# The copies of the sample's caches issued on ACT's queue in the first projection instead of on SP's in the time mixing

### Which function is being tuned?

```python
def even_mix(x, shift_prev, s0, conv_prev, w_in, w_out, rw, conv_w):
    p = x @ w_in
    pA, zA, pB, zB = jnp.split(p, [...], axis=-1)
    yA, shift_new, s_new = rwkv7_mix(pA, shift_prev, s0, *rw)
    yB, conv_new = short_conv_mix(pB, conv_prev, conv_w)
    y = jnp.concatenate([yA * jax.nn.silu(zA), yB * jax.nn.silu(zB)], axis=-1) @ w_out
    return y, shift_new, s_new, conv_new

# layer 1, sample group, window of W rows (W = 128, 512, 2048), T = 8 new rows
kcat = jnp.concatenate([kv_buf[:, :, 0], k], axis=1)
vcat = jnp.concatenate([kv_buf[:, :, 1], v], axis=1)
...
new_buf = jnp.stack([kcat, vcat], axis=2)[:, Wb + T - keep:]   # old rows 8.. then the 8 new rows
```

### What was edited?

`shift_caches` is no longer given to `time_mix`, which issued it on SP ahead of the loads of its second step. `project_in` now gets it and ACT calls it once, after it has copied out the first odd tile from the first chunk's end on (with 15 tiles in the first chunk: tile 15).

```diff
-        def copy_out(eng, copy, parity, out_sem, split, split_w):
+        def copy_out(eng, copy, parity, out_sem, split, split_w, also=None):
...
                 copy(stage[0:rows, n % NB, 0:cw], ps[n % NB][0:rows, 0:cw]).then_inc(out_sem, 1)
+                if also is not None and n == ends[0] + 1 - (ends[0] + 1 + parity) % 2:
+                    also(eng)
...
-            copy_out(act, nc.scalar.copy, 1, s["odd_out"], high_part, high_w)
+            copy_out(act, nc.scalar.copy, 1, s["odd_out"], high_part, high_w, beside)
...
             for t in range(STEPS):
-                if t == 1:
-                    beside(sp)
                 if has(t + 3):
                     load(t + 3)
...
-                       x_source=a["xT"], ident=ident, pad_rows=pad_rows)
+                       x_source=a["xT"], ident=ident, pad_rows=pad_rows, beside=shift_caches)
...
-                 o["rwkv"], o["rwkv_sample"], o["shift"], o["shift_sample"], mix_out, shift_caches)
+                 o["rwkv"], o["rwkv_sample"], o["shift"], o["shift_sample"], mix_out)
```

More of the change, by code:

```diff
@@ L94, in _, with project_in @@
                         sp.sem_clear(sem)
-def project_in(nc, ph, x_high, x_low, chunks, kept, x_source=None, ident=None, pad_rows=(), few=None):
+def project_in(nc, ph, x_high, x_low, chunks, kept, x_source=None, ident=None, pad_rows=(), few=None, beside=None):
     NB = 6
@@ L361, in time_mix @@
 def time_mix(nc, ident, p_pad, p_s, p_sp, consts, state_in, rw, y_prompt, y_sample,
-             state_p_out, state_s_out, shift_p_out, shift_s_out, kept, beside):
+             state_p_out, state_s_out, shift_p_out, shift_s_out, kept):
     mu, w0, w2, a0, a2, k_k, k_a, r_k, gn_g, gn_b = rw
```

### Where does the old version spend its time?

One profiled execution on the slowest core, in us unless ns is written; L12 is line 12 of the kernel. 1 busy time (PEld: TensorE's weight loads), 2 busy tenths in 40 slices (PEclk: granted clock), 3 DMA queues, 4 the chain that ended last, 5 costly groups with the idle time before them and its releaser, 6 DMA issues. The chain is left out here.

```text
span 2371.5 us, 49478 instructions; the slowest of 8 cores (2342.8 to 2371.5 us)
## 1 busy us (share of the span) xinstructions
PE 1884.4 (79%) x22061; PEld 1594.2 (67%) x22061; DVE 825.7 (35%) x1463; ACT 411.9 (17%) x873; POOL 886.1 (37%) x487
## 2 busy tenths in 40 slices
PE   4999999999993657878788888088968999963354
PEld 4999999999992546777777777034436777752221
DVE  3200000000001627878887876144441000041224
ACT  2100000000000212333333333011211000031210
POOL 3111111113314515656565653366632557400102
PEclk9999999999996768998989899598878999976777
DMA  7411122112214491121212110654513333248422
GB/s 195 131 65 51 66 68 68 64 63 82 81 44 105 104 162 40 41 65 41 65 40 65 40 41 12 179 189 151 158 30 123 112 111 108 76 121 178 148 87 73
DMA packets 112795, 215.98 MB, mean 91 GB/s; under 512 B 14508, under 2 KB 64356, under 8 KB 112408
## 3 DMA queue, kind: packets, MB, share of 16 engines
q1 hardware_dynamic: 102448, 171.26, 26.6%
q0 software_dynamic: 10112, 41.53, 5.3%
q10 hardware_dynamic: 24, 0.02, 0.0%
HBM read 161.94 MB, written 69.26 MB: 97 GB/s over the span
## 5 line engine op out<-in xcount | busy, mean ns | idle before, releaser
L196 PE MATMUL ei_ps<-ei_w_high,x_high 128*128 128x336 f32 (+4 forms) x1616 | 493.3, 305 | 30.0 <-DVEq L240 23.1
L196 PE MATMUL ei_ps<-ei_w_high,x_low 128*128 128x336 f32 (+4 forms) x1616 | 493.8, 306 | 0.0
L196 PE MATMUL ei_ps<-ei_w_low,x_high 128*128 128x336 f32 (+4 forms) x1616 | 493.4, 305 | 0.0
L196 PEld LDWEIGHTS ei_ps<-ei_w_high,x_high 128*128 128x128 f32 (+2 forms) x1616 | 296.4, 183 | 32.4 <-DVEq L240 23.1
L196 PEld LDWEIGHTS ei_ps<-ei_w_low,x_high 128*128 128x128 f32 (+2 forms) x1616 | 296.7, 184 | 1.8
L196 PEld LDWEIGHTS ei_ps<-ei_w_high,x_low 128*128 128x128 f32 (+2 forms) x1616 | 295.8, 183 | 1.8
L225 DVE COPY ei_stage<-ei_ps 128x336 f32<-128x336 f32 (+4 forms) x101 | 48.3, 479 | 587.3 <-PE ei_ps L196 587.3
L161 POOL TENSOR_TENSOR ei_w_high<-ei_w,ei_one 128x2688 fp32r<-128x2688 f32 (+1 forms) x13 | 54.2, 4166 | 505.9 <-PE ei_ps L196 497.4
L1164 PE MATMUL eo_b<-eo_w,eo_yT 128*128 128x512 f32 (+1 forms) x352 | 178.1, 671 | 8.7 <-ACT eo_yT L1279 8.7
L196 PE MATMUL oi_ps<-oi_w_high,x_high 128*128 128x512 f32 (+1 forms) x352 | 142.7, 405 | 6.1 <-POOL oi_w_low L164 6.1
L225 ACT COPY ei_stage<-ei_ps 128x336 f32<-128x336 f32 (+4 forms) x101 | 42.1, 416 | 599.3 <-PE ei_ps L196 599.3
(11 more groups left out here) (269 smaller groups left out, 3254.0 us busy)
## 6 DMA issues: line engine op xcount, KB each, us to landing
oi_w<-in_odd_w_in POOLq DMA_DIRECT2D x10, 2048.0 KB, 9.9
s_p<-ei_stage SPq DMA_DIRECT2D x120, 168.0 KB
eo_taps<-s_p SPq DMA_DIRECT2D x30, 512.0 KB, 8.9
em_cur<-s_p SPq DMA_DIRECT2D x32, 384.0 KB, 5.4
em_prv<-s_p SPq DMA_DIRECT2D x32, 384.0 KB, 7.2
ei_w<-in_w_rec POOLq DMA_DIRECT2D x8, 1344.0 KB, 8.5
s_p<-oi_stage SPq DMA_DIRECT2D x42, 256.0 KB, 2.0
out_kv_sample<-in_cache SPq DMA_DIRECT2D x1, 8160.0 KB
```

The costliest lines, as they stand in the source:

```text
L196: mm = nc.tensor.matmul(ps[n % NB][0:rows, 0:cw], x[:, k, lo:lo + rows], y[:, b, k, 0:cw], start=(k == 0 and i == 0), stop=(k == KD - 1 an ...
```

### How fast was the old version?

| what | before |
|---|---|
| median of 3 runs | 2366.89 us (2365.78 to 2381.3) |
| span of the profiled execution (core 2) | 2371.5 us |
| spans of the 8 cores in it | 2342.8 to 2371.5 us |
| PE, POOL, DVE, ACT busy in the span | 1884.4, 886.1, 825.7, 411.9 us |
| the three copies issued, on SP's queue | 815.6 to 816.8 us, 0.57 us each to issue |
| ACT's copies out of `ei_ps`: busy; idle before them, for PE | 42.1 us; 599.3 us |
| POOL's wait for PE before splitting weights in `ei` | 497.4 us in 12 times |
| first and last of the 17 shifts (L541) | 741.4 and 1379.9 us |

### What happened to the run time?

The kernel now needs 0.61% less time.

| | before | after |
|---|---|---|
| median | 2368.66 us (12 runs) | 2356.27 us (12 runs) |
| ratio | 1 | 0.9939, 95% interval 0.9911 to 0.9968 |
| profiled execution: span, its core | 2371.5 us, core 2 | 2352.0 us, core 4 |
| spans of the 8 cores in it | 2342.8 to 2371.5 us | 2319.8 to 2352.0 us |

The change makes the kernel 0.61% faster, 14.4 us.

What follows compares the result with a forecast made beforehand. The prediction took the first projection as bound by PE and the time mixing as a pipeline held up by loads queued behind copies. It summed 2366.9 - 27 + 2 = 2342 us, 8 in 10 between 2330 and 2370 us.

Steps and rivals of the forecast that it cites:

- both terms: Time mixing: 27 us come back; first projection: 2 us of stall are added by the copies.
- 27 us back from the time mixing: Time mixing: taken between at least 18.8 us of load wait and at most 36.5 us of missing matmuls.
- I put 2 us of stall on it: First projection: a store waits its turn behind a 62 KB copy packet holding an engine some 6 us; 2 us lost.
- buffers for 12 tiles: First projection: stage buffers and PSUM banks let a store be about 12 tiles, 45 us, late before PE stops.
- strongest way to the other side: First projection: each small store packet waits for a large one, 8 per engine and store; PE stands 40 us, 2380 us.
- 25 us of free buffers: First projection, slower case: buffers hide about 25 us of the 65 us of copying, so PE stands 40 us.
- 18.8 us in the forecast: Time mixing: POOL's shift waits 29.08 us for loads, the one before 10.29 us; the difference is the least returned.
- the filling of the pipeline: Time mixing: part of the 768 missing matmuls, 36.5 us, is pipeline filling, which stays after the change.
- the 36.5 us that it called the most: Time mixing: 768 matmuls missing while the copies run, at 21 per us; upper limit of the gain.
- Behind 10.4 MB of copies: Time mixing: next chunk's loads stand behind the copies on SP's queue, so POOL's shift waits 29.08 us.

### Why the range held and both terms were too small

**The sum.** Forecast: 27 us back from the time mixing, 2 us lost in the first projection, 2342 us, in a range from 2330 to 2370 us. Measured: 2356.27 us, 14.4 us faster by the ratio. The time lay in the range and the direction was right, but the gain was little over half of what was forecast, and of the three classes the one held likeliest, faster by over 1%, did not come (0.50); within 1% did (0.41). By stages, on the mean of the 8 cores, the time mixing gave back 38.2 us and the first projection took 28.1 us. Two errors, of 11 and of 26 us, partly cancelled: that the time lay in the range is in part luck.

**The step that failed: "I put 2 us of stall on it".** This is the term for what the copies cost the first projection, whose stores to DRAM they delay. It was mis-sized; it measured 28.1 us. The prediction had the parts of the right answer: packets of 62 KB that hold an engine 6 us, a store that waits its turn, 8 packets per engine and store, buffers for 12 tiles. For the forecast it then let a store wait one turn, and kept the 8 turns for its strongest way to the other side. The trace of the kernel after shows turn for turn: in 20 us the copies' queue moved 48 packets and the stores' queue 48, so a store took about 8 x 6.7 us, DVE and ACT stood 48.5 and 50.8 us for one, and PE 24.2 us on the mean. This is the main cause of the measured outcome: of 38.2 us won, 28.1 were paid back. With the same copies at the same place in packets of 4 KB, PE waited 2.2 us and the stage ended 2.2 us late, at an equal load of the DMA engines (0.95 against 0.96); in packets of 16 KB it waited 12.9 us (8.0 us on two cores whose clock was low before the copies began, 14.5 us on the six others). So it is the size of the packets that take turns and not the traffic. The Trainium skill's page "DMA: Bandwidth & Descriptors", section "Queues, rings and completion order", says that each DMA engine goes round the queues that have work and drains one whole packet before it switches; the 48 against 48 packets agree. The same page's section "SWDGE vs HWDGE vs iDMA", where it lists what GpSimd builds for its transfers, prefers packets of at most 4096 B; these copies were issued on ACT, and for them 4 KB instead of 62 KB took PE's wait from 24.2 to 2.2 us.

**The strongest way to the other side.** The prediction's rival, that each small packet of a store waits for a large one until PE stands for 40 us (2380 us), named this very mechanism. It came, at 28.1 us instead of 40: PE waited 24.2 us, and the rest is in line with the clock, 0.79 of 2.4 GHz in the stretch of the stop where it was 1.00 before. The rival took 25 us of free buffers off 65 us of copying; with the 45 us that the prediction itself had counted for its 2 us term, it would have come to 20 us, nearer to the 24.2. It did not make the kernel slower because it was smaller than that and the gain was larger than forecast.

**The gain: 27 us forecast, 38.2 us measured.** That the copies delay the loads of the next chunk was right. Before, POOL waited 30.4 us for that load on the mean of the cores, after it 10.9 us: 19.5 us, beside 18.8 us in the forecast. Of the matmuls missing beyond that the prediction let 8.2 us come back and took the rest for the filling of the pipeline, which would stay; 18.7 us came back, and all 38.2 us are more than the 36.5 us that it called the most. The loss was not over with that load: the step from the fourth to the fifth shift went from 70.9 to 37.6 us and the next from 44.1 to 38.5 us. While the copies run, PE has stops with nothing to wait for, 26 to 34 us in all, and each of the 41 of them that last over 2 us, on the 8 cores, ends 0.8 to 1.6 us after a 16 KB packet of instructions landed within it. So they are waits for instructions, whose packets come late beside the copies. With only 4 MB copied there, over before the next loads are issued, the loads were on time and the time mixing was still 9.8 us longer than without copies. So a second cost of the copies is shown, apart from the loads. How much of the 18.7 us is PE's fetching is not: no run changed the fetching alone, DVE also idled 8.0 to 11.6 us by issue against at most 5.6 us without copies, and PE's granted clock in two stretches beside the copies was 0.71 and 0.69, after the change 0.88 and 0.93. The Trainium skill's page "Runtime: NRT & Kernel Launch", section "Instruction fetch mechanics", says that each engine's sequencer fetches its instructions in blocks of 16 KiB over a DMA queue of its own, and calls the cost of going from one block to the next mostly hidden. The trace agrees on the blocks (16 KB packets, one per 252 instructions of PE); hidden the fetches are without copies, under 3 us of idle, and not beside them, 26 us and more.

**"Behind 10.4 MB of copies".** The prediction had the loads of the next chunk late because they stand behind the copies in SP's queue. That order was not needed for it. With the copies issued on ACT's queue at the old place the ratio to before was 0.9991 and the time mixing was 807.9 us long, against 810.0. Nor do small packets help there: in 4 KB on SP's queue 811.7 us, on ACT's 806.0 us (there with 16.5 us in which ACT did nothing but issue them). Next to what the time mixing does, every form of all three copies cost 35 us or more; next to the first projection it was 28 us with packets of 62 KB, 21 us with 16 KB and 2 us with 4 KB. A likely reason is the slack: the projection's stores may be about 12 tiles late, while POOL waits some 10 us for its load in every step of the time mixing even without copies, so a longer wait there delays the step at once. No run changed that slack, so this is argued and not shown.

### What carries over to other kernels?

Before moving a large copy under another stage, count for each transfer that runs beside it how many packets it has per DMA engine and multiply by the time of one packet of the copy: 8 x 6.7 us is what a store of 168 KB took here. Put the copy where transfers have slack and cut its packets down: 62 KB to 4 KB took the cost in the first projection from 28 us to 2 us. In the time mixing it gave back 4 us at most. But issuing more, smaller packets can hold the issuing engine (20 us here), so do it on one with time to spare. And look for idle time by issue on PE while a copy runs: it belongs to the copy's price.

### What did the runs show of the hardware?

- Copies from DRAM to DRAM at 160 to 175 GB/s, which fill the 16 DMA engines, make PE's instructions late: in the kernel before all 41 stops of PE by issue of over 2 us ended 0.8 to 1.6 us after a packet of 16 KB of its instruction queue had landed within the stop. In the slowest core there were five, of 3.6 to 6.8 us. The time mixing, with 21 matmuls per us, is hit; the first projection, with 6.5 per us, has no such stop. Packets of 4 KB made it milder (13 to 22 us of idle) on ACT's queue and hardly on SP's (21 to 30 us, before 26 to 34). Why the two queues differ is open.
- Queues that had work moved the same number of packets in 20 us, 48, 49 and 48, whether a packet had 65 KB or 1.3 KB; a store of 8 packets per engine so took, by an estimate of 8 turns of 6.7 us, some 53 us, and ACT and DVE stood 50.8 and 48.5 us for one.
- Six copies with packets of 4 KB, the same 10656 KB, kept the engine that issued them for 17 to 21 us; three with packets of 62 KB for 2 us.
- In the slowest core of the kernel after, PE was busy all the time at a granted clock of 1.00 from 100 to 134 us; in 158 to 200 us, which hold the end of its stop of 24 us, the mean was 0.75, so part of it at 1.2 GHz, and from 200 us on, busy again, it had 1.00. With 16 KB packets two cores had 0.82 and 0.81 from 59 to 118 us with PE busy all the time and no copy issued until 108 us; why is open.
